# Reordering the stick-breaking units of a three-layer transformer kernel

### Which function is being tuned?

```python
def ssd_chunked(xh, dt, a, bm, cm):
    ...
    a_cum = jnp.cumsum(a_c, axis=2)
    seg = a_cum[:, :, :, None] - a_cum[:, :, None, :]
    decay = jnp.exp(jnp.where(causal, seg, -jnp.inf))
    cb = jnp.einsum("bclgn,bcsgn->bclsg", c_c, b_c)
    y_diag = jnp.einsum("bclsg,bclsge,bcsgep->bclgep", cb, decay, x_c)
    ...
    y_off = jnp.einsum("bclgn,bcgepn,bclge->bclgep", c_c, prev_states, jnp.exp(a_cum))
    return (y_diag + y_off).reshape(b, s, h, p)

def stick_breaking_attention(q, k, v):
    ...
        log_stay = jnp.where(mask, jax.nn.log_sigmoid(-logits), 0.0)
        log_beta = jax.nn.log_sigmoid(logits)
        later = lax.cumsum(log_stay, axis=3, reverse=True) - log_stay
        w = jnp.where(mask, jnp.exp(log_beta + later), 0.0)
        outs.append(jnp.einsum("bhqk,bhkd->bhqd", w, vb))

def hybrid_mixer(...):
    ...
    y = y.reshape(b, s, SSD_DIM) * jax.nn.silu(z.astype(jnp.float32))
    y_ssd = rmsnorm(y, ssd_norm_g)
    ...
    y_sb = rmsnorm(o.transpose(0, 2, 1, 3).reshape(b, s, SB_DIM), sb_norm_g)
    y_all = jnp.concatenate([y_ssd, y_sb], axis=-1).astype(hn.dtype)
    return y_all @ w_out.astype(hn.dtype)
```

### Which lines change?

Inside a unit the engines' programs are put in another order. TensorE runs the row sums of the next unit, the state-space products and the values ahead of the logits. ScalarE runs the row exponential and the segment exponentials ahead of `soft` and the weights. VectorE runs `ssd_m` ahead of the next bound and `ssd_seg` ahead of the finish. The gating and the scaling by the norm's root move from VectorE to GpSimd; the gain of the norm moves into ScalarE's cast and into VectorE's subtraction, which now stands behind the loop.

```diff
 GpSimd, behind its loop over the state-space halves
+            pool.wait_ge(sf_y, TT)
+            for k in range(4):
+                nc.gpsimd.tensor_tensor(yS[:, k, :], yS[:, k, :], zT[:, k, :], ALU.mult).then_inc(ssd_gated, 1)
+            pool.wait_ge(ssd_gated, 4)
+            pool.wait_ge(ssd_root, 1)
+            for k in range(4):
+                nc.gpsimd.tensor_tensor(zT[:, k, :], yS[:, k, :], rsb[:, :], ALU.mult).then_inc(ssd_scaled, 1)
 TensorE
             for u in range(4 * NP):
+                if u + 1 < 2 * TT:
+                    ssd_rows(u + 1)
                 if u in (3, 5, 7, 9):
                     ssd_out((u - 3) // 2)
+                if u % 4 == 1 and u >= 5:
+                    sb_values(u // 4 - 1)
                 if u + 1 < 4 * NP:
                     logits(u + 1)
                 later(u)
-                if u + 1 < 2 * TT:
-                    ssd_rows(u + 1)
-                if u % 4 == 0 and u:
-                    sb_values(u // 4 - 1)
...
 ScalarE
             for u in range(4 * NP):
+                if u + 1 < 2 * TT:
+                    ssd_er(u + 1)
+                if u < 2 * TT:
+                    ssd_e(u)
+                if u in (3, 5, 7):
+                    split_to(splits_until(m0 + (u - 3) // 2, m0))
+                if u in (11, 12):
+                    for k in range(2 * (u - 11), 2 * (u - 11) + 2):
+                        act.wait_ge(ssd_gated, k + 1)
+                        A(zT[:, k, :], yS[:, k, :], ACT.Square).then_inc(ssd_sq, 1)
+                if u == 13:
+                    act.wait_ge(ssd_sum, 1)
+                    link(A(rsb[:, :], bank[0], ACT.Ln, scale=1.0 / SD, bias=eps[:, 1:2]))
+                    A(rsb[:, :], rsb[:, :], ACT.Exp, scale=-0.5).then_inc(ssd_root, 1)
+                if u in (10, 14):
+                    k = (u - 10) // 4
...
+                    high(nsb, k)
+                    square(nsb, k)
                 if u + 1 < 4 * NP:
                     soft(u + 1)
+                if u == 15:
+                    for k in range(4):
+                        act.wait_ge(ssd_scaled, k + 1)
+                        A(h_hi[:, k, :], zT[:, k, :], ACT.Identity, scale=col("ssd_norm_g_2", k)).then_inc(ssd_cast, 1)
                 act.wait_ge(sb_sums, u + 1)
                 if u >= 8:
                     act.wait_ge(sb_pv, u // 4 - 1)
                 A(WTv(u), Zv(u), ACT.Exp).then_inc(sb_weight, 1)
-                if u < 2 * TT:
-                    ssd_e(u)
-                if u + 1 < 2 * TT:
-                    ssd_er(u + 1)
-                if u in (2, 4, 6):
-                    split_to(splits_until(m0 + u // 2 - 1, m0))
-                if u == 11:
...
 VectorE
                 V.tensor_tensor(dg, dg, triu_s.unsqueeze(1).broadcast_to([P, 2, P]), ALU.mult).then_inc(sb_soft, 1)
+                if 1 <= u <= 2 * TT:
+                    ssd_m(u - 1)
                 if u + 1 < 4 * NP:
                     bounded(u + 1)
-                if 1 <= u <= 2 * TT:
-                    ssd_m(u - 1)
-                if u in (4, 6, 8):
-                    ssd_state((u - 4) // 2)
+                if u + 1 < 2 * TT:
+                    ssd_seg(u + 1)
                 if u in (3, 5, 7, 9):
                     ssd_finish((u - 3) // 2)
-                if u + 1 < 2 * TT:
-                    ssd_seg(u + 1)
+                if u in (3, 5, 7):
+                    ssd_state((u - 3) // 2)
...
-                if u in (2, 4, 6):
-                    split_to(splits_until(m0 + u // 2 - 1, m0))
-                if u == 10:
-                    for k in range(4):
-                        V.tensor_tensor(yS[:, k, :], yS[:, k, :], zT[:, k, :], ALU.mult).then_inc(ssd_gated, 1)
-                if u == 13:
-                    dve.wait_ge(ssd_root, 1)
-                    for k in range(4):
-                        V.scalar_tensor_tensor(zT[:, k, :], yS[:, k, :], col("ssd_norm_g_2", k), rsb[:, :],
-                                               ALU.mult, ALU.mult).then_inc(ssd_scaled, 1)
...
+                if u in (4, 6, 8):
+                    split_to(splits_until(m0 + (u - 4) // 2, m0))
+                if u in (11, 15):
+                    low(nsb, (u - 11) // 4)
+            for k in range(4):
+                dve.wait_ge(ssd_cast, k + 1)
+                V.scalar_tensor_tensor(h_lo[:, k, :], zT[:, k, :], col("ssd_norm_g_2", k), h_hi[:, k, :],
+                                       ALU.mult, ALU.subtract).then_inc(ssd_low, 1)
```

More of the change, by code:

```diff
@@ L1507, in _ @@
                 later(u)
-                if u + 1 < 2 * TT:
-                    ssd_rows(u + 1)
-                if u % 4 == 0 and u:
-                    sb_values(u // 4 - 1)
                 if u == 12:
-                    pe.wait_ge(ssd_sq, 1)
                     for k in range(4):
+                        pe.wait_ge(ssd_sq, k + 1)
                         last = mm(bank[0], ones[:], zT[:, k, :], start=(k == 0), stop=(k == 3))
@@ L1954, in _ @@
             for u in range(4 * NP):
+                if u + 1 < 2 * TT:
[14 more added lines that the diff above has]
+                    k = (u - 10) // 4
+                    if k == 0:
+                        act.wait_ge(sf_ty, TT)
+                    act.wait_ge(sb_out, k + 1)
+                    high(nsb, k)
+                    square(nsb, k)
                 if u + 1 < 4 * NP:
                     soft(u + 1)
+                if u == 15:
+                    for k in range(4):
+                        act.wait_ge(ssd_scaled, k + 1)
+                        A(h_hi[:, k, :], zT[:, k, :], ACT.Identity, scale=col("ssd_norm_g_2", k)).then_inc(ssd_cast, 1)
                 act.wait_ge(sb_sums, u + 1)
@@ L1960, in _ @@
                 A(WTv(u), Zv(u), ACT.Exp).then_inc(sb_weight, 1)
-                if u < 2 * TT:
-                    ssd_e(u)
-                if u + 1 < 2 * TT:
-                    ssd_er(u + 1)
-                if u in (2, 4, 6):
-                    split_to(splits_until(m0 + u // 2 - 1, m0))
-                if u == 11:
-                    for k in range(4):
[L1969 to L1975, removed]
-                if u == 13:
-                    for k in range(4):
[L1978 to L1983, removed]
+            act.wait_ge(sb_out, 3)
+            high(nsb, 2)
+            square(nsb, 2)
             act.wait_ge(sb_out, NP)
```

### What did one profiled run look like?

One profiled execution on the slowest core, in us unless ns is written; L12 is line 12 of the kernel. 1 busy time (PEld: TensorE's weight loads), 2 busy tenths in 40 slices (PEclk: granted clock), 3 DMA queues, 4 the chain that ended last, 5 costly groups with the idle time before them and its releaser, 6 DMA issues.

```text
span 2344.2 us, 36267 instructions
## 1 busy us (share of the span) xinstructions
PE 2155.8 (92%) x15673; PEld 1163.9 (50%) x15673; DVE 1133.3 (48%) x1692; ACT 825.8 (35%) x1338; POOL 261.2 (11%) x332
## 2 busy tenths in 40 slices
PE   6798889999999998799889999998987888999998
PEld 3646554444444442688634444454465435444444
DVE  4755764445333447544454445333535554555221
ACT  3333763322223347212243223333324434323122
POOL 2501331000001010222110000011001012100000
PEclk8898999999999997899989999998998999999999
DMA  4452002333222310200013332332320011332320
GB/s 129 118 137 73 2 1 72 108 108 91 98 96 93 92 34 5 87 4 3 3 54 100 99 108 80 127 123 62 112 72 19 1 54 57 105 105 94 108 90 36
DMA packets 203843, 173.61 MB, mean 74 GB/s; under 512 B 20416, under 2 KB 179332, under 8 KB 203684
## 3 DMA queue, kind: packets, MB, share of 16 engines
q1 hardware_dynamic: 203130, 171.22, 24.0%
q10 hardware_dynamic: 554, 0.07, 0.0%
HBM read 169.18 MB, written 2.10 MB: 73 GB/s over the span
## 4 chain that ended last, share of the span: by engine, by line
PE 80%; DVE 9%; ACT 6%; issue 3%; POOL 2%; SPq 0%; DMA 0%; POOLq 0%; DVEq 0%; ACTq 0%
PE banks L1068 48%; PE banks L1111 16%; PE banks L1314 5%; POOL arena L929 2%; PE banks L1149 2%; ACT w_hi L1554 1%; DVE w_lo L2024 1%; PE banks L1326 1%; ACT arena L1659 1%; PE banks L1169 1%; PE banks L1483 1%; DVE banks L2120 1%; PE banks L1126 1%; ACT arena L1669 1%; PE banks L1486 1%
## 5 line engine op out<-in xcount | busy, mean ns | idle before, releaser
L1068 PE MATMUL banks<-arena,w_hi 128*128 128x512 f16 (+1 forms) x2112 | 613.1, 373 | 6.2 <-DVE arena L2044 3.9
L2024 DVE TENSOR_TENSOR w_lo<-wring,w_hi 128x2048 bf16<-128x2048 f32 (+3 forms) x162 | 356.2, 2200 | 460.2 <-ACT w_hi L1554 456.6
L1554 ACT ACTIVATE w_hi<-wring 128x2048 f16<-128x2048 f32 (+3 forms) x162 | 294.6, 1821 | 460.5 <-PE banks L1111 266.0
L1068 PE MATMUL banks<-arena,w_lo 128*128 128x512 f16 (+1 forms) x1056 | 394.4, 373 | 0.0
L1111 PE MATMUL banks<-arena,w_hi 128*128 128x512 f16 x1216 | 362.8, 380 | 10.9 <-DVE xT L2099 4.4
L1068 PEld LDWEIGHTS banks<-arena,w_hi 128*128 128x128 f16 x2112 | 206.7, 98 | 245.9 <-DVE arena L2044 5.7
L1068 PE MATMUL banks<-h_hi,w_hi 128*128 128x512 f16 (+1 forms) x680 | 262.0, 385 | 17.3 <-DVE h_lo L2044 12.2
L1068 PE MATMUL banks<-h_lo,w_hi 128*128 128x512 bf16 (+1 forms) x680 | 261.5, 385 | 0.0
L1068 PE MATMUL banks<-h_hi,w_lo 128*128 128x512 f16 (+1 forms) x680 | 261.3, 384 | 0.0
L929 POOL TENSOR_TENSOR arena<-arena,ntmp 128x512 f32<-128x512 f32 (+1 forms) x80 | 102.9, 1287 | 1324.4 <-ACT ntmp L1584 1261.1
L1111 PE MATMUL banks<-arena,w_lo 128*128 128x512 f16 x608 | 230.9, 380 | 0.0
(11 more groups left out here) (382 smaller groups left out, 2627.6 us busy)
## 6 DMA issues: line engine op xcount, KB each, us to landing
wring<-in_w_ffn_in SPq DMA_DIRECT2D x88, 512.0 KB, 5.2
wring<-in_w_ff SPq DMA_DIRECT2D x32, 1024.0 KB, 5.1
wring<-in_w_ffn_out SPq DMA_DIRECT2D x20, 1024.0 KB, 5.0
wring<-in_rw_w_in SPq DMA_DIRECT2D x11, 1024.0 KB, 5.2
wring<-in_w_in SPq DMA_DIRECT2D x11, 1024.0 KB, 5.2
wring<-in_nsa_w_in SPq DMA_DIRECT2D x7, 1024.0 KB, 5.2
wring<-in_w_mem_kv SPq DMA_DIRECT2D x4, 1024.0 KB, 6.1
wring<-in_w_o SPq DMA_DIRECT2D x4, 1024.0 KB, 6.6
```

What stands on the lines that cost most here:

```text
L1068: last = mm(v, p[0], p[1], start=(i == 0), stop=(i == len(prods) - 1))
L1554: A(w_hi[:, at[0] % NSPLIT, 0:w["size"]], wring[:, w["slot"], 0:w["size"]], ACT.Copy).then_inc(split_hi, 1)
L2024: V.tensor_tensor(w_lo[:, sl, 0:w["size"]], wring[:, w["slot"], 0:w["size"]], w_hi[:, sl, 0:w["size"]], ALU.subtract).then_inc(split_lo, 1)
```

### How long did it take before?

| what | value |
|---|---|
| time, median of 3 runs | 2348.53 us (2347.48 to 2350.18) |
| the profiled execution's own time | 2346.11 us |
| its span in the trace | 2344.2 us |
| TensorE busy, share of the span | 2155.8 us, 92% |
| VectorE, ScalarE, GpSimd busy | 1133.3, 825.8, 261.2 us |
| the 16 units in the trace | from 1744.5 to 1869.9 us |
| gating on VectorE, L2622, four operations together | 2.48 us |
| GpSimd product or sum of 128x512, L929, mean of one | 1287 ns |

### What did the forecast say?

TensorE was taken as busiest but waiting in the first nine units on a serial tail. Saving 17.1 us, perhaps 2 more from the split, less about 5, gave 14 to 15 net: 2334 us, in 8 of 10 cases 2325 to 2342.

### What happened to the run time?

Run time went down by 0.68%.

The changed kernel takes 2332.59 us (median of 4 runs, 2332.28 to 2332.74) against 2348.09 us before (median of 4, one run more than in the table of the kernel before): 15.5 us less, a ratio of 0.9932 with a 95% interval of 0.9919 to 0.9945. Its profiled execution took 2332.74 us; the span in the trace is 2331.0 us.

A forecast was written before the change was run, and what follows sets the result against it.

The forecast's parts named there:

- The diagnosis: Units 0 to 8: TensorE idles 22.3 of 80.1 us, mostly for VectorE's mask, late because VectorE awaits ScalarE's row exponential.
- The tail's price, 17.1 us: Behind units 0 to 6: segment exponentials, row exponential and masked add, 2.44 us a unit, 17.1 us saved in all.
- about 5 given back: First two units and one unit in four with too short a product: new waits cost about 5 us of the gain.
- the unit behind the one with the shortest product: One unit in four has too short a product to hide the next chain; counted within the about 5 us.
- The weight split "may add 2": The weight split, moved elsewhere in its unit, may add 2 us to the gain.
- Units 10 to 15, counted as nothing: These units keep their order; gating moved to GpSimd has slack, so nothing is counted, or a microsecond from the scaling.
- The slower ending that was feared: Slower case, about 2354 us: state-space products delay every bound and GpSimd's scaling comes too late; chance of slower 0.03.
- Its first condition: On TensorE, state-space products ahead of the logits delay every bound; part of the about 2354 us case.
- its second: GpSimd's scaling comes too late for the output projection; part of the about 2354 us case.

### Why the prediction came out as it did

**Main cause.** In the kernel before, units 0 to 6 ended in a serial tail: segment exponentials, row exponential and masked add ran behind the weights, and only then could the maximum, the mask and TensorE's suffix products follow. With only the row sums and the exponentials moved to the head of the unit, the kernel took 2336.65 us, 11.9 of the 15.5 us. With the exponentials alone put back the changed kernel took 2362.38 us, with the row sums alone put back 2354.97 us, both slower than the kernel before (2348.5 and 2350.1 us beside them): the two moves work as a pair. The second cause is the place of one weight split: with the splits alone put back the changed kernel took 2338.99 us, 6.4 us more. In the traces the pair shortens units 0 to 8 by 10.55 us, and putting the split back costs the changed kernel 7.0 of its 17.5.

**The diagnosis: right.** The prediction read TensorE's idle time as a wait for VectorE's mask, held up by ScalarE's row exponential. Those waits fell from 19.7 to 3.1 us over units 0 to 8, and VectorE's wait for the row exponential from 28.1 to 1.5. One thing that it said of the change is not in the diff: the state-space products stood ahead of the logits before as well, and on TensorE only the row sums and the values move.

**The tail's price, 17.1 us, less about 5 given back: nearly right in sum, its price too high.** The 17.1 us took the row behind unit 3, 2.44 us, for all seven units. In the chain of waits of the kernel before the whole tail stands behind units 0 to 3 and 5 (2.34 to 2.51 us each), 1.66 us of it behind unit 6 and none behind unit 4, 13.6 us together. With the row sums and exponentials moved alone, mask waits fell by 15.7 us, and a new wait for the masked add ahead of the row sums came to 6.0 us. The net of 12 us that the prediction gave these moves stands against 11.9 us in time (7 to 14 by the interval) and 10.55 us in the traces. Of where the given-back time would lie, one place was right, the first units, where the row sums wait for the first masked add (2.8 us). Another was wrong: the unit behind the one with the shortest product was to stay uncovered, but in unit 5 the state-space products and the values fill the gap, and the mask waits that remain in the changed kernel are in units 3 and 6 (1.1 and 2.0 us). In unit 6 VectorE's finish, state update and copy of the values, 3.4 us in the chain of waits, stand ahead of the maximum.

**The weight split "may add 2": the step that was mis-sized.** It measured 6.4 us. The trace of the kernel before has a split of 4.1 us in the chain of waits, and half of it was counted; nearly all of it was a wait of TensorE, 3.98 us in unit 7 with the splits put back. The rest is the clock: behind that wait the 12 matmuls of the unit took 5.23 us, without it 2.65, the two levels of one clock (the granted clock over these products is 0.50 behind the wait, which is 1.2 GHz, and 1.00 without it, which is 2.4 GHz). The prediction counted idle time only. Over units 0 to 8 the shorter matmuls make 4.9 of the 17.5 us, as the granted clock went from 0.83 to 0.92.

The Trainium skill, on the page "TensorE: Matmul & The Clock Gate", section "What's actually happening", has the throttled state as the default, which activity releases. The trace agrees as far as it goes: the same matmuls took 5.23 us right behind TensorE's wait and 2.65 us where it had worked on without one.

**Units 10 to 15, counted as nothing: right.** From the suffix products of unit 9 to the output projection it is 44.40 us before and 44.34 after. With the gating and scaling back on VectorE the kernel took 2328.24 us, no slower than the changed one (ratios 0.9916 and 0.9932, intervals overlap), so the move to GpSimd brought nothing that shows. The slower ending that was feared did not come. Its first condition, state-space products ahead of the logits, held in the kernel before too; its second, scaling too late for the projection, was not met: GpSimd ended it at 1839.6 us, and the projection started at 1855.8.

**The sum.** 2334 was forecast, 2332.59 measured. A gain of 14 to 15 us was forecast; units 0 to 8 gave 17.5 us in the traces, the medians 15.5. The split and the clock gave more than was counted, and that the time came within 1.4 us of the forecast is in part luck. For the traced execution of the changed kernel came to its first row sums 3.5 us later, where the clock was 0.93 in a stretch ahead of the change that had 1.00 before; this start differs from trace to trace, and why the clock fell there is open.

### What carries over to other kernels?

When the busiest engine waits in a chain over several engines, look for work in that chain which does not depend on the step it stands behind; here that was 2.3 to 2.5 us in each of five units, and moving it took both queues at once, as each half without the other left the kernel slower than before (2362.4 and 2355.0 us against 2348.5 and 2350.1). Price a wait of TensorE with the matmuls behind it: 4 us of wait cost 6.6. Check side jobs such as a weight split for their unit: one of 4.1 us was worth 6.4 in the unit where it stood in line.

### What did the runs show of the hardware?

A lower clock also followed a shorter wait. In the changed kernel the 8 wide products of unit 2 took 1.53 us at a granted clock of 1.00, with no wait at the suffix products; those of unit 6, same shape, took 2.74 us at 0.53, behind a wait of 2.01 us. Both units had a wait of 0.57 us ahead of the logits as well. After a wait of 1.11 us in unit 3 the clock stayed at 1.00. TensorE's order of time:

```profile
1764.28 1.53 PE L1490 MATMUL banks<-arena,nones 128*128 128x256 f32 x8
...
1792.39 0.28 PE L1487 MATMUL banks<-masks 128*128 128x128 bf16 x2 [2.01 <-DVE arena L2616]
1792.51 2.74 PE L1490 MATMUL banks<-arena,nones 128*128 128x256 f32 x8
```

VectorE and GpSimd slow each other, and in these places the one that started second was slowed. In the changed kernel the mask takes 0.42 or 0.43 us as a rule, but 1.19 and 1.09 us in two places where GpSimd was already at work; the product of L2579 takes 0.68 or 0.69 us, but 1.75 where GpSimd had started first. At 1782.99 VectorE's product started first: it took 0.69 us, and GpSimd's instruction beside it 1.55 in place of 1.04. VectorE's and then GpSimd's order of time in the changed kernel:

```profile
1770.38 1.19 DVE L2616 TENSOR_TENSOR arena<-arena,masks 128x256 f32<-128x256 f32 x1
1771.49 1.75 DVE L2579 TENSOR_TENSOR h_hi<-h_hi,arena 128x512 f32<-128x512 f32 x1
...
1776.46 0.42 DVE L2616 TENSOR_TENSOR arena<-arena,masks 128x256 f32<-128x256 f32 x1
...
1782.99 0.69 DVE L2579 TENSOR_TENSOR h_hi<-h_hi,arena 128x512 f32<-128x512 f32 x1 [1.55 <-PE banks L1470]
...
1815.42 1.09 DVE L2616 TENSOR_TENSOR arena<-arena,masks 128x256 f32<-128x256 f32 x1
```

```profile
1770.25 1.04 POOL L1014 TENSOR_TENSOR arena<-arena,small 128x512 f32<-128x512 f32 x1 [5.11 <-PE banks L1470]
1771.37 1.33 POOL L1026 TENSOR_TENSOR h_hi<-h_lo,arena 64x512 f32<-64x512 f32 x1
...
1783.03 1.55 POOL L1014 TENSOR_TENSOR arena<-arena,small 128x512 f32<-128x512 f32 x1 [3.79 <-PE banks L1470]
...
1813.73 5.14 POOL L1034 TENSOR_TENSOR arena<-arena 128x512 f32<-128x512 f32 x4 [22.65 <-DVE arena L2586]
```

The Trainium skill, on the page "SBUF — State Buffer", section "Who interferes with whom", says that a VectorE instruction with two SBUF inputs contends with a GpSimd instruction that reads SBUF. The trace agrees: both VectorE instructions read two SBUF tensors. Whether that is why the kernel with the gating and scaling back on VectorE came out at 2328.2 us was not tried; its interval does not separate it from the changed kernel.
